# Two-layer transformer block pair: the hybrid mixer's input projection in split operands, the convolution in pairs of chunks, the token mix at the PSUM eviction

### Which function is being tuned?

```python
h = adaln(x, shift1, scale1)
p = h @ w_in                                   # 512 x 1024 @ 1024 x 2816
p_conv = p[..., :1024]; p_rw = p[..., 1024:]   # 8 and 14 chunks of 128 columns
u = p_conv[..., :512] * sigmoid(p_conv[..., 512:])
u = causal depthwise convolution of u, 31 taps, + conv_b
y_conv = silu(layer_norm(u, conv_ln_g, conv_ln_b))
p_prev = p_rw shifted by one token (the first is 0)
xm = p_rw + (p_prev - p_rw) * mu_shift
# r, k, v, decay, a and g come from xm, then the RWKV-7 scan, its norm, and
y1 = concatenate([y_conv, y_rw]) @ w_out
```

### What was edited?

The projection rounds `hT` (8 blocks) and each weight chunk on ScalarE to fp32r, takes the rest on VectorE (for `hT`) and on GpSimd (for the weights), and makes three fp32r products instead of one f32 product. The first two chunks of weights are loaded in the stage ahead, during the norm. The chunks of the convolution come in pairs, value and gate (`IN_ORDER`); the gate's sigmoid is taken from PSUM, and VectorE runs the taps for two chunks at a time. Side loads are spread, two per weight chunk after the first four. For the 14 chunks of the scan ScalarE evicts twice, once weighed by 1 - mu and once by mu, and GpSimd adds the second, shifted by a token, to the first; `rwkv_inputs` loses its mix. Buffers of the later stages are laid into `pT`'s room.

```diff
+IN_ORDER = [c + j * CC for c in range(CC) for j in range(2)] + list(range(2 * CC, IN_CHUNKS))
 hybrid_in, sync:
-                for n in range(SLOTS, IN_CHUNKS):
-                    sp.wait_ge(summed, n - SLOTS + 1)
-                    sp.dma_start(ring[:, n % SLOTS], w_in_dram[n]).then_inc(w_in[n % SLOTS], 16)
-                    side.move(sp, side.steps)
+                for n in range(IN_CHUNKS):
+                    if n + SLOTS < IN_CHUNKS:
+                        sp.wait_ge(w_split, n + 1)
+                        sp.dma_start(raw[:, n % SLOTS], w_in_dram[IN_ORDER[n + SLOTS]]).then_inc(w_in[n % SLOTS], 16)
+                    side.move(sp, side.RING + 2 * n)
 hybrid_in, tensor:
-                            last = nc.tensor.matmul(acc[:, j], ring[:, j, k], g.hT[:, k], start=(k == 0), stop=(k == KD - 1))
+                        last = passes(nc, acc[:, n % SLOTS], (w_hi[:, n % SLOTS, k], w_lo[:, n % SLOTS, k]), (h_hi[:, k], h_lo[:, k]),
+                                      k == 0, k == KD - 1)
 hybrid_in, scalar:
+                def round_(n):
+                    act.wait_ge(w_in[n % SLOTS], 16 * (n // SLOTS) + 16)
+                    if n >= SLOTS:
+                        act.wait_ge(summed, n - SLOTS + 1)
+                    nc.scalar.copy(w_hi[:, n % SLOTS], raw[:, n % SLOTS]).then_inc(w_rounded, 1)
+                round_(0)
+                for k in range(KD):
+                    nc.scalar.copy(h_hi[:, k], g.hT[:, k]).then_inc(h_rounded, 1)
+                round_(1)
+                for n, at in enumerate(IN_ORDER):
+                    act.wait_ge(summed, n + 1)
+                    m = n - CONV_CHUNKS
+                    if m < 0:
+                        if at < CC:
+                            nc.scalar.copy(pT[:, at], acc[:, n % SLOTS]).then_inc(kept, 1)
+                        else:
+                            nc.scalar.activation(bent[:, at - CC], acc[:, n % SLOTS], ACT.Sigmoid).then_inc(kept, 1)
+                    else:
+                        nc.scalar.activation(pT[:, at], acc[:, n % SLOTS], ACT.Copy, scale=rest[:, m:m + 1]).then_inc(weighed, 1)
...
+                        nc.scalar.activation(earlier[:, m % SLOTS], acc[:, n % SLOTS], ACT.Copy, scale=mu[:, m:m + 1]).then_inc(kept, 1)
+                    if n + SLOTS < IN_CHUNKS:
+                        round_(n + SLOTS)
 hybrid_in, gpsimd:
+                def split(n):
+                    pool.wait_ge(w_rounded, n + 1)
+                    nc.gpsimd.tensor_tensor(w_lo[:, n % SLOTS], raw[:, n % SLOTS], w_hi[:, n % SLOTS].bitcast(F32), ALU.subtract).then_inc(w_split, 1)
+                def mix(m):
...
+                    nc.gpsimd.tensor_tensor(pT[:, at, 1:], pT[:, at, 1:], earlier[:, m % SLOTS, :SEQ - 1], ALU.add).then_inc(mixed, 1)
 hybrid_in, vector:
+                for k in range(KD):
+                    dve.wait_ge(h_rounded, k + 1)
+                    v.tensor_tensor(h_lo[:, k], g.hT[:, k], h_hi[:, k].bitcast(F32), ALU.subtract).then_inc(h_split, 1)
                 for n in range(side.steps):
                     side.add(dve, n)
-                dve.wait_ge(bent_done, 1)
-                v.tensor_tensor(u[:, :, PAD:], pT[:, :CC], bent, ALU.mult).then_inc(order, 1)
...
+                for first in range(0, CC, PAIR):
+                    taps(first)
 rwkv_inputs, vector:
-                for n in range(N):
-                    then(v.tensor_tensor(diff[:, 1:], p[:, n, :SEQ - 1], p[:, n, 1:], ALU.subtract))
-                    then(v.tensor_scalar(diff[:, 0:1], p[:, n, 0:1], -1.0, None, ALU.mult))
-                    v.scalar_tensor_tensor(xm[:, n], diff[:], mu[:, n:n + 1], p[:, n], ALU.mult, ALU.add).then_inc(mixed, 1)
-                    dve.wait_ge(mixed, n + 1)
 hybrid:
+                def early_loads(sp):
+                    for n in range(2):
+                        sp.dma_start(raw[:, n], a["w_in"][IN_ORDER[n]]).then_inc(w_in[n], 16)
+                normed(nc, g, "hybrid_norm", "ln", early_loads=early_loads)
```

More of the change, by code:

```diff
@@ L1558, in _, with hybrid_in @@
                     nc.scalar.copy(keeps[t], pt[:, t % 2].rearrange("p c n -> p (c n)")).then_inc(kept, 1)
-def hybrid_in(nc, g, name, w_in_dram, conv_w, conv_b, pT, out, side):
-    PAD, CONV_CHUNKS, SLOTS = TAPS - 1, 2 * CC, 2
+def hybrid_in(nc, g, name, w_in_dram, mu_dram, conv_w, conv_b, pT, out, raw, w_in, early, side):
+    PAD, CONV_CHUNKS, SLOTS, PAIR = TAPS - 1, 2 * CC, 2, 2
+    MIXED = IN_CHUNKS - CONV_CHUNKS
     with Stage(nc, name) as s:
-        ring = s.sb("ring", [P, SLOTS, KD, P])
+        s.adopt(w_in, early)
+        h_hi, h_lo = s.sb("h_hi", [P, KD, SEQ], F32R), s.sb("h_lo", [P, KD, SEQ], F32R)
+        w_hi, w_lo = s.sb("w_hi", [P, SLOTS, KD, P], F32R), s.sb("w_lo", [P, SLOTS, KD, P], F32R)
+        earlier, u = s.sb("earlier", [P, SLOTS, SEQ]), s.sb("u", [P, CC, PAD + SEQ])
         w, b = s.sb("w", [P, CC, TAPS]), s.sb("b", [P, CC])
+        mu, rest = s.sb("mu", [P, MIXED]), s.sb("rest", [P, MIXED])
         bent = g.mod[:, 0:CC * SEQ // D].rearrange("p a (b n) -> p (a b) n", n=SEQ)
-        u = s.sb("u", [P, CC, PAD + SEQ])
         acc = s.ps("acc", [P, SLOTS, BANK])
-        w_in = [s.sem(f"w_in{j}") for j in range(SLOTS)]
-        summed, kept = s.sem("summed"), s.sem("kept")
-        loaded, bent_done, order = s.sem("loaded"), s.sem("bent_done"), s.sem("order")
+        h_rounded, h_split, w_rounded, w_split = (s.sem(x) for x in ("h_rounded", "h_split", "w_rounded", "w_split"))
+        summed, kept, weighed, mixed = (s.sem(x) for x in ("summed", "kept", "weighed", "mixed"))
+        loaded, rest_made, padded, gated, tapped = (s.sem(x) for x in ("loaded", "rest_made", "padded", "gated", "tapped"))
         side = side(s)
@@ L1576, in _ @@
             def _(sp):
[L1577 to L1580, removed]
+                for dst, src in ((w, conv_w), (b, conv_b), (mu, mu_dram)):
+                    sp.dma_start(dst[:], src).then_inc(loaded, 16)
                 side.move(sp, side.RING)
-                for n in range(SLOTS, IN_CHUNKS):
-                    sp.wait_ge(summed, n - SLOTS + 1)
-                    sp.dma_start(ring[:, n % SLOTS], w_in_dram[n]).then_inc(w_in[n % SLOTS], 16)
-                    side.move(sp, side.steps)
+                for n in range(IN_CHUNKS):
[3 more added lines that the diff above has]
+                    side.move(sp, side.RING + 2 * n)
                 side.end(sp)
@@ L1589, in _ @@
             def _(pe):
[L1590 to L1594, removed]
-                            last = nc.tensor.matmul(acc[:, j], ring[:, j, k], g.hT[:, k], start=(k == 0), stop=(k == KD - 1))
-                        last.then_inc(summed, 1)
+                for n in range(IN_CHUNKS):
+                    pe.wait_ge(w_split, n + 1)
+                    if n >= SLOTS:
+                        pe.wait_ge(kept, n - SLOTS + 1)
+                    for k in range(KD):
+                        if n == 0:
+                            pe.wait_ge(h_split, k + 1)
+                        last = passes(nc, acc[:, n % SLOTS], (w_hi[:, n % SLOTS, k], w_lo[:, n % SLOTS, k]), (h_hi[:, k], h_lo[:, k]),
+                                      k == 0, k == KD - 1)
+                    last.then_inc(summed, 1)
@@ L1598, in _ @@
             @block.scalar
             def _(act):
[L1600 to L1608, removed]
@@ L1609, in _ @@
-                nc.scalar.activation(bent, pT[:, CC:CONV_CHUNKS], ACT.Sigmoid).then_inc(bent_done, 1)
-                keep(CONV_CHUNKS, IN_CHUNKS)
+                def round_(n):
+                    act.wait_ge(w_in[n % SLOTS], 16 * (n // SLOTS) + 16)
+                    if n >= SLOTS:
+                        act.wait_ge(summed, n - SLOTS + 1)
[3 more added lines that the diff above has]
+                    nc.scalar.copy(h_hi[:, k], g.hT[:, k]).then_inc(h_rounded, 1)
@@ new lines, in _ @@
+                round_(1)
[8 more added lines that the diff above has]
+                    else:
+                        act.wait_ge(rest_made, 1)
+                        nc.scalar.activation(pT[:, at], acc[:, n % SLOTS], ACT.Copy, scale=rest[:, m:m + 1]).then_inc(weighed, 1)
+                        if m >= SLOTS:
+                            act.wait_ge(mixed, m - SLOTS + 1)
+                        nc.scalar.activation(earlier[:, m % SLOTS], acc[:, n % SLOTS], ACT.Copy, scale=mu[:, m:m + 1]).then_inc(kept, 1)
+                    if n + SLOTS < IN_CHUNKS:
+                        round_(n + SLOTS)
@@ new lines, in _ @@
+            @block.gpsimd
+            def _(pool):
+                def split(n):
+                    pool.wait_ge(w_rounded, n + 1)
+                    nc.gpsimd.tensor_tensor(w_lo[:, n % SLOTS], raw[:, n % SLOTS], w_hi[:, n % SLOTS].bitcast(F32), ALU.subtract).then_inc(w_split, 1)
+                def mix(m):
+                    at = CONV_CHUNKS + m
+                    pool.wait_ge(weighed, m + 1)
+                    pool.wait_ge(kept, at + 1)
```

(88 more changed lines are left out.)

3 lines of the change are left out of this document (removed).

### Where does the old version spend its time?

One profiled execution on the slowest core, in us unless ns is written; L12 is line 12 of the kernel. 1 busy time (PEld: TensorE's weight loads), 2 busy tenths in 40 slices (PEclk: granted clock), 3 DMA queues, 4 the chain that ended last, 5 costly groups with the idle time before them and its releaser, 6 DMA issues. The chain is left out here.

```text
span 3828.5 us, 45287 instructions
## 1 busy us (share of the span) xinstructions
PE 3060.7 (80%) x15491; PEld 2457.1 (64%) x15491; DVE 2435.3 (64%) x4029; ACT 1271.8 (33%) x2122; POOL 821.3 (21%) x607
## 2 busy tenths in 40 slices
PE   5989849967886899494378464877788999999995
PEld 2876736647665666241256353777788888888884
DVE  1767646545675564566733556887763777877777
ACT  2335334434552543012101012254443333333331
POOL 0001110310120012000012001365453433433331
PEclk9999979988997999696689686898889999999998
DMA  4851359943034896521000012215556888888884
GB/s 181 306 212 31 115 194 359 358 168 118 1 113 158 332 355 252 188 76 36 14 14 1 6 61 67 66 64 164 156 174 237 311 314 333 321 325 327 323 323 176
DMA packets 229526, 701.46 MB, mean 183 GB/s; under 512 B 30054, under 2 KB 109030, under 8 KB 210806
## 3 DMA queue, kind: packets, MB, share of 16 engines
q1 hardware_dynamic: 182428, 478.19, 34.6%
q0 software_dynamic: 46944, 221.27, 15.9%
HBM read 642.20 MB, written 57.18 MB: 183 GB/s over the span
## 5 line engine op out<-in xcount | busy, mean ns | idle before, releaser
L441 PE MATMUL peer_chunks_low<-peer_chunks_down_hi,peer_chunks_bent_hi 128*128 128x512 f32 x768 | 300.1, 391 | 3.6 <-DVE peer_chunks_bent_lo L2751 3.3
L443 PE MATMUL peer_chunks_low<-peer_chunks_down_hi,peer_chunks_bent_lo 128*128 128x512 f32 x768 | 301.0, 392 | 0.0
L442 PE MATMUL peer_chunks_low<-peer_chunks_down_lo,peer_chunks_bent_hi 128*128 128x512 f32 x768 | 300.8, 392 | 0.0
L1350 DVE TENSOR_TENSOR moe_blocks_gu_lo<-moe_raw,moe_blocks_gu_hi 128x2048 fp32r<-128x2048 f32 x112 | 251.6, 2287 | 76.5 <-ACT moe_blocks_gu_hi L1314 76.5
L2625 POOL DMA_INDIRECT peer_chunks_got_up<-in_peer_u_rows,peer_rows_at x128 | 199.9, 1562 | 283.6 <-DVE peer_chunks_got_up L2755 272.7
L441 PE MATMUL peer_chunks_risen<-peer_h_hi,peer_chunks_up_hi 128*128 128x384 f32 x640 | 216.2, 338 | 5.5 <-DVE peer_chunks_up_lo L2732 5.4
L443 PE MATMUL peer_chunks_risen<-peer_h_hi,peer_chunks_up_lo 128*128 128x384 f32 x640 | 215.6, 337 | 0.0
L442 PE MATMUL peer_chunks_risen<-peer_h_lo,peer_chunks_up_hi 128*128 128x384 f32 x640 | 215.1, 336 | 0.0
L1314 ACT CAST moe_blocks_gu_hi<-moe_raw 128x2048 fp32r<-128x2048 f32 x112 | 207.6, 1906 | 15.9 <-DMA moe_raw<-in_moe_gate_up 7.3
L441 PE MATMUL moe_blocks_risen<-moe_blocks_gu_hi,moe_blocks_h_hi 128*128 128x512 f32 x448 | 198.5, 443 | 12.8 <-DVE moe_blocks_gu_lo L1350 8.0
L2631 POOL DMA_INDIRECT peer_chunks_got_down<-in_peer_v,peer_rows_at x128 | 131.3, 1026 | 270.7 <-DVE mod L2767 264.3
(11 more groups left out here) (658 smaller groups left out, 8097.9 us busy)
## 6 DMA issues: line engine op xcount, KB each, us to landing
moe_raw<-in_moe_gate_up SPq DMA_DIRECT2D x32, 2048.0 KB, 9.6
hT<-in_peer_u SPq DMA_DIRECT2D x128, 512.0 KB, 6.9
hT<-in_peer_v SPq DMA_DIRECT2D x128, 512.0 KB, 5.3
fox_o<-in_side_w SPq DMA_DIRECT2D x72, 512.0 KB, 5.9
peer_w<-peer_ahead_stage SPq DMA_DIRECT2D x24, 1024.0 KB, 6.7
peer_chunks_weights<-peer_w SPq DMA_DIRECT2D x128, 192.0 KB, 5.2
moe_raw_dn<-in_moe_down SPq DMA_DIRECT2D x16, 1024.0 KB, 8.9
hT<-in_moe_down SPq DMA_DIRECT2D x16, 1024.0 KB, 7.2
```

The lines of the kernel that those rows point to most:

```text
L441: nc.tensor.matmul(out, l_hi, r_hi, start=start, stop=False)
L442: nc.tensor.matmul(out, l_hi, r_lo, start=False, stop=False)
L443: return nc.tensor.matmul(out, l_lo, r_hi, start=False, stop=stop)
L1350: v.tensor_tensor(gu_lo[:, n % 2, quarter(q)], raw[:, n % GU_SLOTS, quarter(q)], gu_hi[:, n % 2, quarter(q)].bitcast(F32), ALU.subtract).t ...
```

### How long did it take before?

| what | value |
| --- | --- |
| time, median of 3 runs | 3834.5 us (3829.78 to 3834.51) |
| profiled execution, its own time | 3830.91 us |
| span in the profile | 3828.5 us |
| mean granted TensorE clock of the span | 0.895 |
| projection, its weights on TensorE | first product at 1567.1 us, last at 1748.4 us |
| granted clock, 1563 to 1599 and 1599 to 1656 us | 0.78, 0.82 |
| granted clock, 1656 to 1750 us; TensorE busy in it | 1.00; 93.00 of 94.00 us |
| granted clock, 1765 to 1797 us; TensorE busy in it | 0.50; 0 us |
| first load of `w_in`, first and last tap on VectorE | 1563.3 us, 1659.2 us, 1739.8 us |
| wait of VectorE for the sigmoid | 40.1 us |
| wait of TensorE for `w_in`, in two places | 31.5 us |
| token mix on VectorE, first and last start | 1772.5 us, 1795.5 us |
| ScalarE: rounding 128x2048 to fp32r, copying a bank | 1906 ns, 586 ns |

### What did the forecast say?

TensorE bounded the projection's stage before; VectorE was to bound it after. From 3834.5 us, 34 us less in that stage and 23 us less from the mix gave 3777 us, range 3757 to 3800 us.

### Did it help?

Run time went down by 0.6%.

The changed kernel takes 3807.86 us (median of 4 runs, 3806.09 to 3811.64) against 3832.14 us of the kernel before (4 runs, 3826.21 to 3834.51): a ratio of 0.994 with a 95% interval of 0.9923 to 0.9957. It is faster, by 24 us, where 57 us were forecast, and it lies 8 us above the forecast range.

The account below looks back on a forecast made before the run.

Parts of the forecast that it names:

- TensorE done 132 us into the projection's stage, by 0.36 us for a triple of 256 columns, doubled: Projection's stage: 176 triples of 512 columns need about 127 us, so TensorE is done some 132 us in.
- the chain of eviction, rounding and split: Projection's stage, per chunk: feeding takes 4.0 to 4.7 us and hides narrowly behind 5.7 us of the next chunk's products.
- VectorE becomes the bound: Projection's stage: VectorE, no longer TensorE, sets the end, with rests of hT, side rows, taps and gates.
- The side rows end 65 us in: Projection's stage: 24 side rows, 29 us of VectorE work, end about 65 us in, their loads let out two per chunk.
- Taps and gates take 84 us, as before: Projection's stage, after the side rows: 124 tap operations take 81 us on VectorE, as before, and four gates 3 us.
- the mild way to err: GpSimd and VectorE slow each other by a fifth: 16 us on the taps, still 3793 us; no separate chance given.
- The stage ends 150 us in, 34 to 37 us less than before: Projection's stage: ends about 150 us in against 187, 37 us less, of which 34 are kept for uneven waits.
- The mix that leaves VectorE gives 23 us in the next stage, and GpSimd's adds hide beside the products: Stage of the scan's inputs: the mix, all on the path, saves 23 us; its adds on GpSimd hide beside products.
- The strongest way to a slower kernel, half the TensorE clock during the products: Projection's stage: TensorE granted 0.5 of its clock, products about 254 us, kernel about 3884 us; chance of slower 0.02.

### Why was the prediction wrong in size?

The forecast was 3777 us, 57 us less than before; 3807.86 us were measured, 24 us less. The direction was right, and the part that was lost, 33 us of the forecast 57, has one cause.

**Main cause.** The change gives GpSimd 83 us of work on SBUF (22 splits of weights, 14 adds of the token mix) beside VectorE's side rows and taps, and VectorE instructions that read two tensors from SBUF and these GpSimd operations shut each other out. While GpSimd was busy for 42.82 of 55 us, VectorE got through 38 instructions at 1.45 us each; once GpSimd was silent, 0.66 us each. With GpSimd's splits and adds left out, and as many products, roundings, loads and taps as with them, the kernel took 3768.52 us instead of 3807.86: the collision costs 39 us (37 by the ratios to the kernel before, 0.9843 and 0.994), and without it the time would lie 8 us below the forecast. That kernel leaves out the rests of the weights and the shifted part of the mix, so it measures the collision and is no version to use.

- *TensorE done 132 us into the projection's stage, by 0.36 us for a triple of 256 columns, doubled.* Right: 127 us, and the chain of eviction, rounding and split did hide behind the products.
- *VectorE becomes the bound.* Right: TensorE is done at 1692 us, the taps at 1753 us.
- *The side rows end 65 us in.* Mis-sized: 73 us (1638.0 - 1565.3), since 21 of them took 1930 ns instead of 1284 in the mean, and the eight rests of `hT` ahead of them 8.8 us instead of 5. Without GpSimd they ended 63 us in, so the pacing of the loads had been read rightly.
- *Taps and gates take 84 us, as before.* This is the step that failed: 115 us (1638.0 to 1753.4). Their durations were carried over from a stage in which GpSimd did nothing to one in which it does 83 us of work. Without GpSimd they took 84 us to the microsecond (1629.3 to 1713.1). With 22 GpSimd subtractions put beside the taps of the old kernel, the taps took 128 us instead of 81, and that kernel 3872.88 us (one run) instead of 3828.6. The forecast named such a slowing, by a fifth and 16 us, as the mild way to err, so the size of a risk that it had seen was guessed and not read.
- *The stage ends 150 us in, 34 to 37 us less than before.* 188 us instead, and 3 us more than before up to the convolution's norm. Without GpSimd the taps ended 147 us in.
- *The mix that leaves VectorE gives 23 us in the next stage, and GpSimd's adds hide beside the products.* The first half is right, 42.9 us became 18.8. The second is not: the adds hid from TensorE but held up VectorE; with them alone cut to 2 elements per partition the kernel took 3791.91 us, 16 us less, 13 of them in the projection's stage. So the move of the mix nets some 8 to 11 us, not 23.
- *The strongest way to a slower kernel, half the TensorE clock during the products.* It did not come: the granted clock was 0.93 in the first 72 us of the stage and 1.00 in the next 55.

The page "SBUF — State Buffer" of the Trainium skill, section "Who interferes with whom", states it (DVE is VectorE): "A DVE instruction with two SBUF inputs contends with a GpSimd instruction that reads SBUF". The trace agrees: taps with two tensors from SBUF took 966 ns in the mean, and with their running sum moved to PSUM 745 ns, beside the same work of GpSimd, whose adds fell from 1793 to 1361 ns. By the same page of the Trainium skill (section "SBUF: two separate sides") the one that starts first keeps the ports for its whole instruction and the other waits. That fits the taps of up to 2925 ns beside splits of 2629 ns, but not what GpSimd met: an operation on 2 elements took 36.02 us, as long as some 55 VectorE instructions of 0.66 us, and, with the three products undone, an add on 128x511 took 37.63 us. Here the measurement decides: a gapless stream of such VectorE instructions kept GpSimd out past the end of each single one.

Why GpSimd is kept out in one place and gets in after a few taps in another stays open. The pause between its operations doesn't settle it: beside gapless taps GpSimd was kept out after pauses of 4.28, 4.73, 5.19 and 6.56 us, but once also with none (the operation of 40.25 us), and it was let in after one of 4.10 us and after those of 0.36 to 2.25 us. Nor does the size: operations on 2 elements and on 128x511 were both kept out. What decides it was not tried.

### What carries over to other kernels?

Work moved to GpSimd is not free because GpSimd was idle: when VectorE runs instructions with two tensors from SBUF beside it, reckon most of GpSimd's busy time as VectorE's (0.70 us for each us in the changed kernel, by the 55 us less 38 instructions of 0.66 us, over 42.82 us; 0.75 with subtractions beside the old taps), or GpSimd as waiting until the VectorE stream ends. Look at what the moved work runs beside, and carry no duration from a stage where GpSimd is silent to one where it works. A cheap way out is to keep one of the two tensors in PSUM: with the taps' running sum in four free banks the full kernel took 3781.22 us, 27 us less than with it in SBUF (24 by the ratios, 0.9876 and 0.994), and a tap there cost 745 ns, where it costs 739 in SBUF with GpSimd silent.

### What did the runs show of the hardware that was not expected?

- The exclusion starves as well as delays. A GpSimd operation on 128x2 elements, 190 ns by itself, took 36.02 and 40.25 us beside gapless taps, and TensorE waited 66.3 us for the two. Making GpSimd's work tiny made the kernel slower than leaving it whole: 3819.31 us against 3807.86 (ratios 0.9979 and 0.994, their intervals apart).
- The stream let go at a change of kind: in the same run GpSimd got in at 1670.8 us, just as the gates of the second pair (two tensors) ended and its first taps (one tensor) began.
- An f32 instruction with one SBUF tensor and its output in SBUF was held up as well: the first taps took 2602 ns in the mean beside GpSimd's subtractions, 542 without; with their output in PSUM they took 798 to 802 ns, in the run where splits and adds went on. So reading two tensors is not the only way to collide; why the first taps do is not shown.
- Three products of split operands of 128x512 take 0.69 us (1570.4 to 1691.8 us for 175 triples), one f32 product 0.86 us (1567.1 to 1748.4 us less 31.5 us of waiting, for 175).
